# Key and value chunks of a paged cache moved forward in a one-core layer kernel, a partition-wide maximum in the set-up, and the forget projection in column groups

**Profile.** The page is one execution under the profiler, slowest core; times in us unless marked ns, Lnnn a source line. Parts: engine busy times, 40 slices in busy tenths (PEclk is TensorE's granted clock), DMA queues, the critical chain, the costliest instruction groups (busy, mean ns, idle before and its releaser), DMA issues.

```text
span 898.3 us, 9756 instructions
## 1 busy us (share of the span) xinstructions
PE 764.2 (85%) x3872; PEld 361.6 (40%) x3872; DVE 532.6 (59%) x659; ACT 171.3 (19%) x359; POOL 260.4 (29%) x271
## 2 busy tenths in 40 slices
PE   4979999789999999998997897858999888879720
PEld 1623333234444443334432434335555555545400
DVE  3196896878489997598799812561333222222238
ACT  3200211021131233132301210322111111111002
POOL 2462124334244342222355400002232212212100
PEclk9889999999999995585599798658999999999975
DMA  8999599998988999999989937655999999999733
GB/s 347 396 409 406 208 352 362 416 417 339 369 306 293 385 376 419 386 399 419 370 307 416 421 122 302 258 214 196 410 408 410 411 409 411 410 410 406 282 151 155
DMA packets 67140, 311.80 MB, mean 347 GB/s; under 512 B 12195, under 2 KB 12687, under 8 KB 42006
## 3 DMA queue, kind: packets, MB, share of 16 engines
q1 hardware_dynamic: 39994, 161.11, 45.6%
q0 software_dynamic: 24496, 145.65, 41.1%
q10 hardware_dynamic: 2604, 4.40, 1.3%
HBM read 304.42 MB, written 14.98 MB: 356 GB/s over the span
## 4 chain that ended last, share of the span: by engine, by line
PE 42%; DMA 25%; DVE 22%; issue 5%; SPq 3%; ACT 2%; POOL 1%; ACTq 0%; POOLq 0%; DVEq 0%
PE bank L556 8%; DVE R_kv L1512 6%; PE bank L974 6%; DMA R_kv<-in_w_expert_up_dram 5%; DVE R_sc L1514 5%; PE bank L521 4%; DMA R_kv<-in_cache_v_dram,kv_index 4%; PE bank L811 3%; PE bank L998 3%; DMA R_w<-in_w_expert_up_dram 3%; DMA R_q<-in_w_expert_up_dram 3%; DMA R_cm<-in_w_ada_dram 3%; DMA R_cm<-in_w_expert_up_dram 3%; PE bank L394 2%; DMA R_kv<-in_w_ada_dram 2%
## 5 line engine op out<-in xcount | busy, mean ns | idle before, releaser
L556 PE MATMUL bank<-R_h,R_w 128*128 128x512 f32 x320 | 145.2, 603 | 0.0
L1514 DVE TENSOR_REDUCE R_sc<-R_kv 128x32 f32<-128x2048 f32 x61 | 139.5, 2286 | 2.1
L2132 POOL DMA_INDIRECT R_kv<-in_cache_k_dram,kv_index x61 | 86.2, 1413 | 171.0 <-DVE R_sc L1514 102.5
L1512 DVE TENSOR_TENSOR R_kv<-R_kv,R_m 128x2048 f32<-128x2048 f32 x53 | 121.3, 2289 | 16.0 <-DMA R_kv<-in_cache_k_dram,kv_index 15.9
L2132 POOL DMA_INDIRECT R_kv<-in_cache_v_dram,kv_index x59 | 64.8, 1098 | 125.5 <-DVE R_sc L1514 65.6
L556 PEld LDWEIGHTS bank<-R_h,R_w 128*128 128x128 f32 x320 | 59.3, 192 | 76.5 <-issue 75.4
L2194 POOL DMA_INDIRECT expert_rows_scratch<-R_h,R_m x32 | 32.1, 1004 | 186.6 <-DVE R_h L1988 186.6
L521 PE MATMUL bank<-R_kv,R_sc 128*8 128x512 f32 x472 | 72.9, 705 | 12.9 <-DMA R_kv<-in_cache_v_dram,kv_index 12.9
L1979 DVE COPY R_h<-bank 128x128 f32<-128x128 f32 x32 | 9.3, 292 | 103.0 <-PE bank L990 103.0
L1983 DVE SCALAR_TENSOR_TENSOR R_h<-bank,R_m 128x512 f32<-128x512 f32 x32 | 24.0, 751 | 72.1 <-PE bank L998 72.1
L976 PE MATMUL bank<-R_kv,R_h 128*64 128x256 f32 x208 | 49.0, 390 | 0.0
(11 more groups left out here) (377 smaller groups left out, 1267.5 us busy)
## 6 DMA issues: line engine op xcount, KB each, us to landing
R_cm<-in_w_ada_dram SPq DMA_DIRECT2D x19, 1024.0 KB, 9.5
R_kv<-in_w_expert_up_dram SPq DMA_DIRECT2D x13, 1024.0 KB, 22.9
R_kv<-in_w_expert_down_dram SPq DMA_DIRECT2D x13, 1024.0 KB, 22.5
R_w<-in_w_in_dram SPq DMA_DIRECT2D x12, 1024.0 KB, 11.8
R_w<-in_w_ada_final_dram SPq DMA_DIRECT2D x8, 1024.0 KB, 9.5
R_q<-in_w_expert_gate_dram SPq DMA_DIRECT2D x7, 1024.0 KB, 16.1
R_q<-in_w_expert_up_dram SPq DMA_DIRECT2D x7, 1024.0 KB, 22.6
R_q<-in_w_expert_down_dram SPq DMA_DIRECT2D x7, 1024.0 KB, 21.8
```

The source lines that it names most:

```text
L556: last = nc.tensor.matmul(out, l, r, start=(k == 0), stop=(k == KD - 1))
L1512: V.tensor_tensor(keys[:, :, :], keys[:, :, :], spread(q, [P, CH, HW]), ALU.mult).then_inc(S["k_products"], 1)
L1514: V.reduce_sum(scores[:, b, s * CH:(s + 1) * CH, :], keys.rearrange("p r (h d) -> p r h d", h=H), AX.X)\
L2132: pool.indirect_dma_start(kv_flat[ring_slot[g]][:, :], None, k_rows if kind == "k" else v_rows, bass.IndirectOffsetOnAxis(kv_index[:, n:n ...
```

**Old kernel.**

- time, median of 3 runs: 896.72 us (895.13 to 905.35)
- span of the profiled execution: 898.3 us
- TensorE matmul busy: 764.2 us (85%)
- VectorE busy: 532.6 us (59%)
- GpSimd busy: 260.4 us (29%)
- moved by DMA: 311.80 MB, mean 347 GB/s
- chain that ended last: PE 42%, DMA 25%, DVE 22%, issue 5%

**Computes.**

```python
def _mixer_inputs(h, w_in, b_forget):
    proj = h @ w_in
    q, k, v, f, u, gate_b, gate_c = jnp.split(proj, cuts, axis=-1)
    logf = jax.nn.log_sigmoid((f + b_forget).astype(jnp.float32))      # f: 8 columns, one per head
    ...
def _fox_sample(q, k_new, v_new, logf_new, cache_k, cache_v, cache_logf, page_table):
    k_past = cache_k[page_table].reshape(bsz, past, N_HEADS, HEAD_DIM)
    v_past = cache_v[page_table].reshape(bsz, past, N_HEADS, HEAD_DIM)
    ...
    cum = jnp.cumsum(jnp.concatenate([f_past, logf_new], axis=1), axis=1)
    s = jnp.einsum('bqhd,bkhd->bhqk', q, k_all).astype(jnp.float32) * (HEAD_DIM ** -0.5)
    s = s + cq - ck
    p = jax.nn.softmax(s, axis=-1).astype(v_all.dtype)
    return jnp.einsum('bhqk,bkhd->bqhd', p, v_all)
# then: out projection, second norm, router, experts, final norm
```

**Patch.** Six key chunks and four value chunks are taken from behind the loop and handled earlier: 24 key chunks ahead of the loop in place of 21, 35 in it in place of 32, 5 behind it in place of 11; 6, 40 and 18 value chunks in place of 5, 37 and 22. The order in which chunks are loaded follows, and the steps of the samples' softmax and the gathering of their outputs move with them. GpSimd does one `partition_all_reduce` on a constant tile in the set-up; nobody reads its result. The prompt's part of the forget projection, eight matmuls accumulating in 8 rows of a bank, becomes eight in the four column groups of 32, two in each, a copy to SBUF by ScalarE and one matmul that adds the groups. VectorE does one more decay step and key chunk before it waits for it. In the second half, ScalarE's order changes in a few places.

```diff
-        w_f = view(R_m, 2576, [KD, H])
+        w_f = view(small, 0, [KD, H])
+        warm = view(R_t, 3392, [H])
...
-        VALUES_AFTER = {2: (3, 4, 5, 6, 7)}
+        VALUES_AFTER = {2: (2, 3, 4, 5, 6, 7)}
         def step_values(w):
-            return 2 if w % 6 == 5 else 1
+            return 2 if w % 4 == 3 else 1
+        K_PROMPT = 24
+        def step_keys(w):
+            return 2 if w in (3, 6, 9) else 1
+        def keys_after(w):
+            return K_PROMPT + sum(step_keys(i) for i in range(w + 1))
...
         def value_at(m):
             if m < V_PROMPT:
-                return 14.5 + 1.1 * m
+                return 16.0 + 1.1 * m
             if m < V_PROMPT + len(in_step):
-                return 21.5 + in_step[m - V_PROMPT]
+                return keys_after(in_step[m - V_PROMPT]) - 0.5
             if m < NKV - NCH:
-                n = m - V_PROMPT - len(in_step)
-                return 53.0 + 0.8 * n if n < 6 else 58.0 + 0.75 * (n - 6)
+                return keys_after(NT * H - 1) + 0.6 * (m - V_PROMPT - len(in_step))
...
-        WIDE = 100
+        WIDE = 110
...
+            for half in range(2):
+                for j in range(4):
+                    k = 4 * half + j
+                    last = nc.tensor.matmul(bank[4][32 * j:32 * j + 32, :], small[:, k * H:k * H + 32], h_t[:, k, 0:T],
+                                            start=(half == 0), stop=(half == 1))
+            last.then_inc(S["f_done"], 1)
             for k in range(KD):
-                nc.tensor.matmul(bank[4][0:H, :], w_f[:, k, :], h_t[:, k, 0:T], start=(k == 0), stop=(k == KD - 1))
-            for k in range(KD):
-                last = nc.tensor.matmul(bank[6][0:H, 0:B], w_f[:, k, :], h_t[:, k, T:T + B],
-                                        start=(k == 0), stop=(k == KD - 1))
-            last.then_inc(S["f_done"], 1)
+                nc.tensor.matmul(bank[6][0:H, 0:B], w_f[:, k, :], h_t[:, k, T:T + B],
+                                 start=(k == 0), stop=(k == KD - 1))
             sample_section(1, bank[7])
+            pe.wait_ge(S["ln_ready"], 1)
+            nc.tensor.matmul(bank[4][0:H, :], sel8[:, :], s_part[:, :], start=True, stop=True).then_inc(S["f_done"], 1)
             prompt_section(1)
...
-            out_tile(0, (1, 3, 5, 7))
-            out_tile(1, (1, 3, 5, 7))
+            out_tile(0, (3, 7))
+            out_tile(1, (3, 7))
...
@@ ScalarE
+            act.wait_ge(S["f_done"], 1)
+            copy(s_part[:, :], bank[4][:, :]).then_inc(S["ln_ready"], 1)
             new_rows(1)
...
@@ VectorE
             decay_step(1)
             k_chunks(1)
-            dve.wait_ge(S["f_done"], 1)
+            decay_step(2)
+            k_chunks(1)
+            dve.wait_ge(S["f_done"], 2)
...
-            k_chunks(2)
+            k_chunks(K_PROMPT - next_k[0])
...
-                k_chunks(1)
+                k_chunks(step_keys(w))
...
@@ GpSimd, set-up
+            G.memset(small[:, KD * H:96], 0.0)
             G.memset(small_one[:, :], 1.0).then_inc(S["consts_ready"], 1)
+            step(G.partition_all_reduce(warm[:, :], ones[:, 0:H], P, RED.max))
```

More of the change, by code:

```diff
@@ L335, in build @@
         LAST_ADA_AT = range(19, 27)
-        OWN_AT = {4: 0, 11: 1, 18: 2, 25: 3, 31: 4}
-        COLS_AT = {5: 0, 12: 1, 19: 2, 26: 3}
-        EXP_AT = {5: 2, 13: 3, 21: 4, 29: 5}
+        OWN_AT = {3: 0, 9: 1, 16: 2, 22: 3, 29: 4}
+        COLS_AT = {4: 0, 10: 1, 17: 2, 23: 3}
+        COLS_BACK_AT = {6: 0, 12: 1, 19: 2, 25: 3}
+        TOP_AT = {0: 2, 6: 3, 13: 4, 20: 5, 28: 6}
+        SHIFT_AT = {1: 2, 7: 3, 14: 4, 21: 5, 29: 6}
+        EXP_AT = {2: 2, 8: 3, 15: 4, 22: 5, 30: 6}
         LATE = (0, 1, 2, 3, NT)
@@ L366, in top_after @@
         def top_after(b):
-            return (12, 17)[b] if b < 2 else 8 * b + 7
+            return (13, 18)[b] if b < 2 else 8 * b + 7
         turn_after = {}
@@ L915, in _ @@
             values(1)
-            out_tile(0, (1, 3, 5, 7))
-            out_tile(1, (1, 3, 5, 7))
+            out_tile(0, (3, 7))
+            out_tile(1, (3, 7))
             gather_values(5)
-            values(2)
+            values(1)
             turn_rows(0)
             route(0)
-            values(2)
+            values(1)
+            out_tile(2, (3, 7))
             gather_values(6)
-            out_tile(2, (5, 7))
             turn_rows(1)
@@ L931, in _ @@
                     values(1)
-            values(1)
+            values(3)
             sample_sums()
@@ L1129, in new_rows @@
                 act.wait_ge(S["row_done"], s + 1)
+                if s == 1:
+                    act.wait_ge(S["f_done"], 2)
                 copy(s_part[:, :], bank[7][:, :]).then_inc(S["samp_evac"], 1)
@@ L1337, in choice_exp @@
                 nc.scalar.activation(values, values, ACT.Exp).then_inc(S["route_exp"], 1)
-            sample_exp(6)
             own_heads(5)
@@ L1343, in _ @@
             rows_turned(0)
+            second_norm(1)
+            sample_exp(7)
+            rows_out(1)
             own_heads(6)
-            second_norm(1)
-            rows_out(1)
-            sample_exp(7)
             rows_turned(1)
@@ L1572, in _ @@
             V.tensor_tensor(f_a[:, :], f_a[:, :], f_t[:, :], ALU.max).then_inc(S["f_taken"], 1)
-            decay_step(2)
-            k_chunks(1)
             decay_step(3)
@@ L1578, in _ @@
             k_chunks(1)
-            dve.wait_ge(S["ln_ready"], 1)
+            dve.wait_ge(S["ln_ready"], 2)
             step(V.scalar_tensor_tensor(f_t[:, :], f_t[:, :], 0.0, f_a[:, :], ALU.min, ALU.subtract))
@@ L1589, in _ @@
             step(V.tensor_copy(decay[:, :, PPP - 1, :], tail[:, :, :]))
-            k_chunks(1)
+            k_chunks(2)
             dve.wait_ge(S["row_evac"], 3)
@@ L1749, in _ @@
                     conv_roots()
[L1750 to L1756, removed]
+                if w in TOP_AT:
+                    sample_top(TOP_AT[w])
+                if w in SHIFT_AT:
+                    sample_shift(SHIFT_AT[w])
+                if w in COLS_BACK_AT:
+                    own_columns(COLS_BACK_AT[w])
+                    sample_sum(COLS_BACK_AT[w])
                 if w % H == 0 and w:
@@ L1907, in _ @@
             k_chunks(2)
[L1908 to L1911, removed]
             residual(0)
```

**Effect.** New time over old: 1.0164, so slower.

The changed kernel takes 914.27 us (median of 5 runs, 907.03 to 917.70); the kernel before, on the same chip, 897.86 us (5 runs). The ratio is 1.0164 (95% interval 1.0111 to 1.0217): slower by 1.6%. (The ratios here are worked out over the single runs and differ a little from the quotients of the medians, here 1.018.) The forecast was 881.5 us.

The account below looks back on a forecast made before the run. DMA, VectorE or TensorE could set the pace up to the last value chunk. Behind the loop 17 us gained, less 5 us given back, plus some 3 us from the projection: 15 us off 896.7, so 881.5 us, range 868 to 893.

Parts of the forecast that it names:

- The gain behind the loop: Behind the loop, 439 to 545 us: TensorE's gaps mostly close, 12 us, plus 5 us for four value chunks, so 17 us.
- The forget projection and the first maximum: Before the loop: projection about 2 us instead of 6.85, some 3 us gained; GpSimd's 9.6 us start-up goes into the set-up.
- with the fuller DMA later in the loop I give back about 5 us, after what the holes return: Up to the loop's end: a net cost of about 5 us, taken off the 17 us gained behind the loop.
- idle DMA time: DMA idle a tenth of 92 to 247 us and 8 us of 247 to 322, together 24; ten chunks cost some 26.
- up to 9 us: From 247 to 322 us, where VectorE is 95% busy: two added key chunks cost up to 9 us.
- holes of the DMA: Idle DMA times; the change removes two causes: VectorE's 10.8 us projection wait and GpSimd's 9.6 us before its first maximum.
- The forecast's way to slower: Loop ends 20 us later, TensorE at half clock in waits, tail gains only 12 us: 905 us; over 1% slower 0.06.

**Why the prediction was wrong.**

The forecast was 881.5 us, 15 us less than before (896.7 less 15 is 881.7, a slip of 0.2 us); the change took 914.27 us, 16.4 us more. The main cause: the loop over the pairs of query tile and head grew by 23.6 us (235.4 to 259.0 us in the profiled executions) and ended 27.7 us later, where I had put down some 5 us for everything ahead of its end. The larger part of the loss, some 13 us, is two new waits that the moved chunks made in it: without them the kernel took 901.27 us. Moving the chunks alone, without the two small parts, costs 2.3% (921.57 us against 900.52 us for the kernel before beside it, ratio 1.0233, interval 1.0190 to 1.0275).

- **The gain behind the loop: right in size, only half right in its parts.** I expected 17 us from six key chunks and four value chunks fewer: 12 us of closed gaps of TensorE and 5 us of its work. From the loop's last step to the last value chunk it took 120.1 us before and 100.6 us after, 19.5 us less. In this stretch TensorE's idle time fell by 7.1 us (12.5 to 5.4 us) and its busy time by 11.9 us; 5 us of that are the value chunks, and the rest goes with a higher granted clock (0.83 to 0.90), which I had not counted. That the sum came out is in part luck.
- **The forget projection and the first maximum: the work moved as I said, the worth of the projection is not shown.** The column-group matmuls took 1.90 us in place of 6.85 us, and GpSimd's 9.6 us of start-up moved into the set-up. With these two alone the kernel took 895.21 us against 900.52 us, ratio 0.9921 (0.9891 to 0.9952). The projection, put at 3 us, took 900.31 us alone (ratio 0.9979, 0.9946 to 1.0011), no clear gain: VectorE's wait fell from 10.8 to 5.6 us there, and a new one of 4.4 us for ScalarE came up behind it.
- **The step that failed: "with the fuller DMA later in the loop I give back about 5 us, after what the holes return".** It took idle DMA time (24 us, ahead of the loop and in its first 18 steps) for room into which ten chunks could go, and priced the rest by transfer time. Two things were wrong in it.
  1. *I counted no new waits.* The change makes two. The weights that TensorE needs late in step 5 now share the DMA with chunks started just before and after them: 17.2 us from issue to landing, 7.7 us before, and GpSimd then stands 18.1 us for TensorE. And the maximum of sample 4 holds up GpSimd's queue for 11.0 us, since VectorE's part of it was placed a step behind the sample's last key chunk. With the maximum one step sooner the kernel took 906.35 us (ratio to before 1.0079, interval 1.0049 to 1.0108); with one key chunk held until the weights had landed, 909.14 us (1.0111, 1.0067 to 1.0156, not clear of the changed kernel by itself); with both, 901.27 us (1.0016, 0.9985 to 1.0047). So these two waits are some 13 us, most of the loss.
  2. *In the first 16 steps the room was not the DMA's to give.* With half of every value chunk's bytes left out, 33 MB, the kernel before took 881.18 us, only 18 us less, and these steps 124 us in place of 125 us: TensorE was busy in 98% of them. With the chunks moved and both waits mended they took 135 us, and 134 us with half the value bytes, so these 10 us are not transfer time. The extra key chunk of step 9 is the clearest part: steps 8 and 9 take 18.6 us with it and 14.5 us when it is placed elsewhere (14.1 us before), about the 4.6 us that it costs VectorE. I had "up to 9 us" for such chunks and then netted it away against holes of the DMA.
- **What the forecast had right about the DMA.** With the chunks moved and both waits mended, half the value bytes took 6 us off the stretch ahead of the loop and 8 us off its last 16 steps (901.27 to 883.16 us in all); in the kernel before these two lost 2 us and none. So there the fuller DMA does have a price.
- **What is left without the two waits is even.** Of the profiled executions, the mended one is 7, 10 and 1 us longer than before in the three stretches up to the loop's end and 19 us shorter behind it. Level with before means worse than the small parts alone: 901.27 us stands against 895.21 us. More mending of the same sort (a decay step and a key chunk ahead of VectorE's wait, GpSimd's selects spread out, a maximum ahead of the loop) gave 901.50 us. With half the value bytes the mended kernel and the one before were also level (883.16 and 881.18 us, within the intervals).
- **The forecast's way to slower had the place right** (the loop ends 20 us later; it ended 27.7 us later), but gave the cause to the added chunks' work and TensorE's clock. The clock did fall in the new waits (0.70 from 230 to 250 us, 1.00 before), to 0.91 over the first 16 steps from 0.99; in the last 16 it was higher than before (0.80, before 0.72), and its mean over the loop was 0.86 in both executions.

What stays open: what exactly makes the weights late. With the loop's three extra key chunks in steps 14, 20 and 26 the kernel took 912.74 us, and the weights of step 5 still took 12.9 us; so the chunks added ahead of the loop or the denser value chunks are enough for a stall, and these were not separated. Of the 10 us in the first 16 steps only the 4.6 us of step 9 were traced to an instruction. And of the stretch ahead of the loop (7 us longer for three key chunks and a value chunk, with the two small parts' gain already in it) it was not settled how much is VectorE's work and how much the transfer.

Of the kernels that load every chunk whole, none was clearly faster than the one with the first partition maximum in the set-up and the forget projection in column groups, and all chunks where they were: 0.9921 of the time before.

**What to carry to other kernels.**

Before work is moved out of a stretch that it bounds, find which engine has slack in the steps that it goes to: idle DMA time there is no room if an engine that handles the data is full. A fixed order on each engine couples the streams, so look at what the moved loads will compete with (here a weight load issued just in time) and at every wait in the queue that issues them (here a maximum between two chunk starts), and place these first. Where a bulk stream shares the DMA with a small urgent load, holding one bulk load back until the urgent one has landed is worth a trial: here it cut the urgent load from 17.2 to 10.6 us.

**What the runs showed of the hardware.**

- Two queues that both had work shared the DMA more nearly by packets than by bytes. From 229 to 246 us of the changed kernel the chunks' queue moved 748 packets and 5.18 MB, the weights' queue 567 packets and 1.13 MB: 6.9 KB a packet against 2.0 KB, and so 18% of the DMA's time for the load that TensorE waited for. The Trainium skill, DMA: Bandwidth & Descriptors, section Queues, rings and completion order, says that a DMA engine goes round the queues that have work and switches at packet boundaries. The trace agrees in kind, with 1.3 packets of the one to 1 of the other; whether the profile counts as packets what that section calls so (it gives some 9 to 17 descriptors for one) no run here shows.
- The first partition maximum of a kernel has idle time of GpSimd ahead of it in the traces read here: 9.3 us at 9 us into the changed kernel, 9.6 us at 136 us into the kernel before, 6.6 us at 138 us with the chunks alone moved. Later ones do not pay it: the one at 132 us in the changed kernel follows its predecessor without a gap.
- A DMA share near one does not show that the DMA is the limit; a run with fewer bytes does. The last 16 steps of the loop have a share of 1.01 in the kernel before and with the chunks moved. With half the value bytes they stayed at 111 us in the first and went from 112 to 104 us in the second (with both waits mended). Over the whole kernel, 33 MB less, 82 us at 410 GB/s, saved 18 us.
